# A mixer layer's projection in two passes, gate rows in its second pass, value products turned round and heads in a new order

**Profiler page.** The page is one execution under the profiler, slowest core; times in us unless marked ns, Lnnn a source line. Parts: engine busy times, 40 slices in busy tenths (PEclk is TensorE's granted clock), DMA queues, the critical chain, the costliest instruction groups (busy, mean ns, idle before and its releaser), DMA issues. The chain is left out here.

```text
span 3027.9 us, 38446 instructions
## 1 busy us (share of the span) xinstructions
PE 2776.0 (92%) x12628; PEld 2027.3 (67%) x12628; DVE 2213.0 (73%) x2320; ACT 1548.2 (51%) x1494; POOL 257.8 (9%) x214
## 2 busy tenths in 40 slices
PE   4999859699999796699999999999999999999993
PEld 2666549355555343588888888878888888888882
DVE  1111266445453686799999999999999999999995
ACT  1222112123333111477777777777777777777774
POOL 0000000000000000011111111111111111111110
PEclk7999969799999897899999999999999999999997
DMA  7122000200000313366438589969766966669993
GB/s 292 63 76 69 29 0 0 75 6 4 6 0 1 115 62 133 127 205 206 157 98 297 194 310 377 378 225 345 233 208 212 378 212 212 212 231 358 377 350 134
DMA packets 254953, 527.31 MB, mean 174 GB/s; under 512 B 26689, under 2 KB 26946, under 8 KB 252770
## 3 DMA queue, kind: packets, MB, share of 16 engines
q1 hardware_dynamic: 238112, 475.58, 43.4%
q0 software_dynamic: 13968, 50.86, 7.1%
q10 hardware_dynamic: 2834, 0.36, 0.1%
HBM read 487.92 MB, written 38.81 MB: 174 GB/s over the span
## 5 line engine op out<-in xcount | busy, mean ns | idle before, releaser
L1875 DVE TENSOR_TENSOR wl<-w,wh 128x2048 fp32r<-128x2048 f32 x580 | 1301.1, 2283 | 27.1 <-ACT wh L1823 21.2
L1823 ACT ACTIVATE wh<-w 128x2048 fp32r<-128x2048 f32 x580 | 1111.0, 1916 | 291.2 <-PE PS L1737 291.2
L1737 PE MATMUL PS<-wh,xTh 128*128 128x512 f32 x1536 | 497.7, 405 | 4.0 <-DVE wl L1875 4.0
L1737 PE MATMUL PS<-wl,xTh 128*128 128x512 f32 x1536 | 475.2, 391 | 0.0
L1737 PE MATMUL PS<-wh,xTl 128*128 128x512 f32 x1536 | 474.5, 390 | 0.0
L1737 PEld LDWEIGHTS PS<-wh,xTh 128*128 128x128 f32 x1536 | 286.0, 189 | 68.1 <-DVE wl L1875 4.9
L1737 PEld LDWEIGHTS PS<-wl,xTh 128*128 128x128 f32 x1536 | 288.7, 188 | 61.6
L1737 PEld LDWEIGHTS PS<-wh,xTl 128*128 128x128 f32 x1536 | 288.7, 188 | 61.5
L1737 PE MATMUL PS<-wh,hTh 128*128 128x512 f32 x768 | 261.7, 422 | 0.0
L436 PE MATMUL PS<-w_in,hx 128*128 128x512 f32 (+5 forms) x768 | 249.6, 483 | 1.6 <-ACT hx L298 1.6
L1737 PE MATMUL PS<-wh,hTl 128*128 128x512 f32 x768 | 241.2, 395 | 0.0
(11 more groups left out here) (333 smaller groups left out, 2821.4 us busy)
## 6 DMA issues: line engine op xcount, KB each, us to landing
w<-in_w_gu_dram SPq DMA_DIRECT2D x512, 512.0 KB, 9.3
w<-in_w_down_dram SPq DMA_DIRECT2D x256, 512.0 KB, 9.5
later_wmod<-in_w_mod_dram SPq DMA_DIRECT2D x8, 2048.0 KB, 8.0
w_in<-in_w_in_dram SPq DMA_DIRECT2D x8, 1112.0 KB, 30.7
wmod<-in_w_mod_dram SPq DMA_DIRECT2D x8, 1024.0 KB, 13.5
x<-in_x_dram SPq DMA_DIRECT2D x8, 512.0 KB, 3.3
w_out<-in_w_out_dram SPq DMA_DIRECT2D x1, 4096.0 KB, 13.0
ox<-in_x_dram SPq DMA_DIRECT2D x8, 512.0 KB, 3.7
```

Of the source, the lines that this page charges most:

```text
L1737: mm = pe.matmul(PS[:, bank + g, :], op[:, k, :], ws[slot][:, kk, g, :], start=False, stop=(last and op is xs[1]))
L1823: act.activation(wh[c % SLOTS][:, :], w[c][:, :], ACT.Copy).then_inc(s_hi, 1)
L1875: dve.tensor_tensor(wl[c % SLOTS][:, :], w[c % NW][:, :], wh[c % SLOTS][:, :].bitcast(F32), ALU.subtract).then_inc(s_lo, 1)
```

**Starting point.**

| what | value |
|---|---|
| median of three | 3035.42 us (3030.49 to 3035.45) |
| profiled execution | 3029.76 us, span 3027.9 us |
| TensorE, VectorE, ScalarE busy | 92%, 73%, 51% of the span |
| modulation stage | 0 to 48.7 us |
| projection | 48.7 to 363.3 us |
| gate rows | 363.6 to 417.3 us; TensorE's granted clock 0.50 from 380 to 420 us |
| attention, heads (760 to 1000 us) | TensorE busy 232.56 of 240 us, clock 0.99 |
| output (1000 to 1150 us) | TensorE busy 130.32, VectorE 114.69 of 150 us, clock 0.87 |
| experts, from 1234 us on | TensorE busy 90% or more in nearly all slices |

**Reference program.**

```python
hx = modulate(rms_norm(x, norm1_g), sh1, sc1); hc = modulate(rms_norm(ctx, norm1_g), csh1, csc1)
# columns of w_in: cq 384, ckv 256, k_rope 32, mq 256, mk 256, mv 512, o 512, gates 16
px, pc = split_cols(hx @ w_in, IN_SPLITS), split_cols(hc @ w_in, IN_SPLITS)
attn_x = blocked_attention(...)                    # 8 heads, 1024 queries, 1280 keys, softmax
h_lat, h_ctx = mlstm_bidirectional(lat, ctxh)      # 4 heads, chunks of 128, both directions
out_x = concatenate([attn_x, mlstm_out(h_lat, px[6], m_norm_g)], axis=-1) @ w_out
x = x + g1 * out_x
x = x + g2 * routed_ffn(modulate(rms_norm(x, norm2_g), sh2, sc2), ...)   # 32 experts, top 4
return rms_norm(x, final_norm_g)
```

**Change tried.**

- The modulation stage loads context tiles and, in chunks of 128 rows with a semaphore each, only the columns mq, mk, mv and gates (w_mixer). The rest of w_in (w_latents) is loaded during the first pass.
- The projection runs over all tiles twice. The first pass makes mq, mk, v, the gates and the later modulation rows, and keeps all ten hx; the second makes cq, ckv and the output gate. The work on gate rows is cut in pieces, one after each tile's latents in the second pass; constants are made on GpSimd. The mLSTM stage begins with its first chunk, behind an added clearing of semaphores and a barrier.
- Attention: a value product takes 128 x 128 probabilities as weights and moves the 65 columns of v, four times for a half; the transposes and copies of the result fall away. q is projected ahead of k, the maxima go in two halves to a bank of their own, and the first head's scores alternate with the value projections. The norm and gate of one mLSTM tile are done on VectorE with every head.
- Output: attn and hsum are transposed as they are; a residual may be one tile late; loops are written out; bias parts are made on GpSimd.
- w_down chunks come in one transfer, not in two halves.

```diff
-                for k in range(KD):
-                    sp.dma_start(m.w_in[:, k, :], w_in_src[k]).then_inc(s_ld, 16)
-                sp.wait_ge(s_ld, 16 * (KD + 3))
+                for t in range(TC):
+                    sp.dma_start((m.x0, m.x1)[t][:, :], csrc[t]).then_inc(m.s_x[t], 16)
+                for k in range(KD):
+                    sp.dma_start(m.wA[:, k, 0:1024], w_in_src[k][:, C_MQ:C_O]).then_inc(m.s_wA[k], 16)
+                sp.dma_start(m.wA[:, :, 1024:1040], a["w_in"].rearrange("l (k p) n -> p (l k) n", p=P)[:, :, C_G:]).then_inc(m.s_wA[KD], 16)
+                sp.wait_ge(s_ld, 16 * 3)
...
+                    if t == 1:
+                        gate_parts()
+                    elif t == 2:
+                        log_gates()
+                    elif t == 3:
+                        gate_rows()
+                        sums(0, NT // 2)
+                    elif t == 4:
+                        sums(NT // 2, NT)
+                        gd.done(dve.tensor_tensor(ra[:, :], ri[:, :], rb[:, :], ALU.subtract))
+                    elif t == 5:
+                        maxima(0, NT // 2)
+                    elif t == 6:
+                        maxima(NT // 2, NT)
+                    elif t == 7:
+                        exponents()
...
+                    if t == 8:
+                        columns(0)
+                    elif t == 9:
+                        columns(1)
...
+                for t in range(NT):
+                    u = t - TC
+                    if u >= 0:
+                        pe.wait_ge(s_ctn, t)
+                        group(t, m.wB, 0, C_Q, C_KV, s_q)
+                    elif t:
+                        pe.wait_ge(s_ctn, t)
+                    group(t, m.wB, 1, C_KV, C_MQ, s_lat)
+                    if t == 3:
+                        gate_transposes()
+                    elif t == 8:
+                        column_transposes(0, (ra, rwi))
...
+                    if t == 9:
+                        column_transposes(1, (rem, rws))
...
-                    mm = pe.matmul(PS[0:VH + 1, O0, :], v[j][:, t, :], probT[:, t, :], start=(t == 0), stop=(t == NT - 1))
+                    for q in range(NQ // 2):
+                        mm = pe.matmul(outs[:, q, :], probT[:, t, q * P:(q + 1) * P], v[j][:, t, :],
+                                       start=(t == 0 and q == 0), stop=(t == NT - 1 and q == NQ // 2 - 1), skip_group_check=True)
                     if t == NT - 1:
                         mm.then_inc(s_pv, 1)
 
-                def output_rows(h, half):
-                    pe.wait_ge(s_ov, 2 * h + (half + 1))
-                    for q in range(NQ // 2):
-                        tr = pe.transpose(PS[:, O0, q * (VH + 1):(q + 1) * (VH + 1)], oT[:, q * P:(q + 1) * P], m.ident[0:VH + 1, 0:VH + 1])
-                    tr.then_inc(s_ot, 1)
...
                 for u in range(NQ):
                     scores(0, 0, u)
-                max_rows(0)
+                    if u < NT - 5:
+                        project_v(u + 5)
+                    if u == 5:
+                        max_rows(0, 0)
+                max_rows(0, 1)
...
+                    if more:
+                        project_q(h + 1, 1 - j)
+                    for n in range(8):
+                        key_scores(h, j, n)
                     if more:
                         project_k(h + 1, 1 - j)
...
-                    before = {4: 0, 6: 1, 8: 2, 10: 3, 13: 4, 16: 5, 19: 6, 21: 7}
+                    slot = {3: 0, 7: 1, 10: 2, 13: 3, 16: 4, 18: 5, 21: 6, 25: 7}
...
+                    if t >= 2:
+                        pe.wait_ge(s_x2, t - 1)
                     project(t, j, 0)
+                    if t + 1 < TX:
+                        cat_transposes(t + 1)
                     project(t, j, 1).then_inc(s_mm, 1)
```

More of the change, by code:

```diff
@@ L217, in phase_projection @@
         wm_src = a["w_mod"].rearrange("l (k p) n -> p (l k) n", p=P)
+        w_in_src = a["w_in"].rearrange("l (k p) n -> (l k) p n", p=P)
         T = PS[:, 6:8, :].rearrange("p b n -> p (b n)")
         xsrc = a["x"].rearrange("b (t p) d -> (b t) p d", p=P)
[L220 to L232, removed]
@@ L234, in after @@
-        def after(kind):
-            return min(kind + 1, 2)
+        DIRS = ((0, 1), (32, -1))
+        ORDER = (list(range(NT)), list(range(TC - 1, -1, -1)) + list(range(NT - 1, TC - 1, -1)))
+        G0 = 3
         with nc.Block() as block:
@@ L266, in _ @@
                                  a["b_mod"][:, M_G1:].rearrange("l (u g n) -> l u g n", g=4, n=P)[:, :, g, :]).then_inc(s_bm, 16)
[L267 to L271, removed]
+                for t in range(TC, NT):
+                    u, j = t - TC, t % 2
+                    sp.wait_ge(s_xn, t - 1)
+                    sp.dma_start(xt[j][:, :], xsrc[u]).then_inc(m.s_x[j], 16)
+                    if u:
+                        sp.wait_ge(s_mu, u)
+                    sp.dma_start(wm[:, :, :], wm_src[:, :, u * 512 + M_G1:u * 512 + M_G1 + 512]).then_inc(s_wm, 16)
+                    if u < KD // 2:
+                        for k in range(2 * u, 2 * u + 2):
+                            sp.dma_start(m.wB[:, k, 0:C_MQ], w_in_src[k][:, 0:C_MQ]).then_inc(s_wB, 16)
+                            sp.dma_start(m.wB[:, k, C_MQ:], w_in_src[k][:, C_O:C_G]).then_inc(s_wB, 16)
+                    if u:
+                        store(u - 1, 1 - j)
@@ L302, in _ @@
                 act.preload_act_table_set("natural_log_exp_and_others")
[L303 to L312, removed]
-                    if x:
-                        act.wait_ge(s_g0, t - TC + 1)
+                x_stats(0)
@@ L316, in tile @@
+                for t in range(NT):
+                    x = t >= TC
+                    if x:
+                        act.wait_ge(s_q, t - TC + 1)
                         act.wait_ge(s_ctn, t)
[L317 to L320, removed]
+                        chain.done(act.activation(junk[:, 0:QL], PS[:, 0, 0:QL], ACT.Square, accum_out=st[:, 1:2]))
+                        rstd(st[:, 1:2], st[:, 5:6], QL, s_qr)
+                    act.wait_ge(s_lat, t + 1)
+                    if t:
@@ L369, in hx_copy @@
                                                 m.cols[:, sh + k:sh + k + 1], ALU.mult, ALU.add)
                     ins.then_inc(s_hxd, 1)
[L372 to L382 removed]
+                x_norm(0)
@@ new lines, in _ @@
+                hx_copy(0)
+                for t in range(NT):
+                    u, j = t - TC, t % 2
+                    if t + 1 < NT:
+                        x_norm(t + 1)
+                        hx_copy(t + 1)
+                    if u >= 0:
+                        if u == 0:
+                            dve.wait_ge(s_bm, 64)
+                        dve.wait_ge(s_mk, u + 1)
+                        if u >= 2:
+                            dve.wait_ge(s_ms[j], 16 * (u // 2))
+                        dve.tensor_tensor(mrow[j][:, :], mraw[:, :], bm[:, u, :], ALU.add).then_inc(s_mr, 1)
+                    dve.wait_ge(s_kv, t + 1)
+                    dve.tensor_copy(m.mk[:, t, :], PS[:, 2, 0:256])
+                    dve.tensor_copy(m.vaug[:, t, 0:2, 0:MV], PS[:, 2, 256:512].rearrange("p (h n) -> p h n", h=2)).then_inc(s_ekv, 1)
@@ new lines, in _, with chunk @@
+                gd = Chain(dve, s_gd)
+                fb = gg[:, :, :].rearrange("p t (q d r) -> p t q d r", q=2, d=2)[:, :, :, :, 0:MH]
+                g4 = m.g16[:, :, :].rearrange("p t (d q h) -> p t d q h", d=2, q=2)
+                f4 = gab[:, :, :].rearrange("p t (d h) -> p t d h", d=2)
+                l4 = gln[:, :, :].rearrange("p t (d h) -> p t d h", d=2)
+                def chunk(r, d, t):
+                    p0, step = DIRS[d]
+                    return r[p0:p0 + MH, t * P:(t + 1) * P][:, ::step]
@@ new lines, in last, with c3, gate_parts @@
+                def last(r, d, t):
+                    p0, step = DIRS[d]
+                    e = t * P + (P - 1 if step == 1 else 0)
+                    return r[p0:p0 + MH, e:e + 1]
+                def c3(r):
+                    return r[:, :].rearrange("p (t n) -> p t n", n=P)
+                def gate_parts():
+                    dve.wait_ge(s_evg, NT)
+                    dve.wait_ge(s_cst, 1)
+                    bias = m.bgates[:, :].rearrange("p (a n) -> p a n", a=1).to_broadcast([P, NT, 16])
+                    gd.done(dve.tensor_tensor(m.g16[:, :, :], m.g16[:, :, :], bias, ALU.add))
+                    for d in range(2):
+                        dve.tensor_copy(fb[:, :, 0, d, :], g4[:, :, d, 0, :])
+                        gd.done(dve.tensor_scalar(fb[:, :, 1, d, :], g4[:, :, d, 1, :], 0.0, None, ALU.min))
+                        gd.done(dve.scalar_tensor_tensor(out=f4[:, :, d, :], in0=g4[:, :, d, 1, :], scalar=-1.0, in1=g4[:, :, d, 1, :],
+                                                         op0=ALU.mult, op1=ALU.max))
+                    dve.sem_inc(s_fa, 1)
@@ new lines, in log_gates, with gate_rows @@
```

(227 more changed lines are left out.)

740 lines of the change are left out of this document (319 added, 421 removed).

**Forecast.** TensorE, busy 92% of the span, was taken to bound the kernel; 18 + 44 + 12 + 0 + 26 - 4 = 96 us off 3035 gives 2939 us. Likeliest 2940 us, 8 in 10 between 2915 and 2972.

**Effect.** The kernel now needs 3.5% less time.

The changed kernel takes 2928.24 us (median of four, 2926.87 to 2928.39) beside 3035.15 us before: a ratio of 0.965, 95% interval 0.9633 to 0.9667, 107 us less. Its profiled execution took 2926.87 us, span 2925.0 us.

What follows compares the result with a forecast made beforehand.

Steps and rivals of the forecast that it cites:

- Gate rows: Seam between last latent copy and first weighted key: 54 us of gate rows move beneath the second pass, net 44 us.
- 4 for the context tiles: Second pass: the context tiles' latents have no work beside them, small losses of 4 us.
- the 8 us allowed for what stays: At the seam, second group of column transposes, its copies and a new barrier stay, about 8 us.
- Start: Modulation to projection: loading only the mixer's columns, chunk by chunk, takes out about 18 us.
- Attention's prologue: Before attention's first key score: five value projections hidden between first head's scores, 1.75 us each; with earlier maxima, 12 us.
- The earlier maxima: Attention's prologue: first maxima come earlier; together with the five hidden value projections, 12 us.
- Attention's heads: TensorE full; 160 turned value products cost 6 us more, dropped transposes return about as much: no change.
- The forecast's strongest way to the other side: Attention: turned products hide neither weight load nor issue, 1.6 us each, costing 110 us, 3049 us; slower given 0.03.
- Output: Output stage: residual wait and clock loss go, gate work moves into attention's VectorE slack, shorter start: 26 us.
- Experts: Expert stage, over half of TensorE's busy span, should stay as it is.

**Why the prediction was right.**

The change made the kernel 107 us faster, where 96 were forecast: 2928.2 us against 2940, within the range of 2915 to 2972. The main cause was forecast, but that the sum came so close is in part luck: two terms were too large (the start by 9.8 us, the output stage by 2.1), three too small (the gate rows with the second pass by 6.8, attention's prologue by 10.5, its heads by 5.5), and a loss of 4.8 us in the mLSTM chunks was no term at all.

- **Gate rows: right, and the main cause.** The 54.0 us between the projection's last copy and the mLSTM's first weighted key, in which TensorE mostly waited for VectorE's scans, became 3.2 us; the projection grew by 4.0. Forecast were 44 us less 4 for the context tiles, whose latents have no work beside them; measured were 46.8 net. Of the term for this seam, the 8 us allowed for what stays was mis-sized: 3.2 us stay. The 4 us have their wait in the trace, where TensorE is idle for 2.3 us behind each of the two context tiles' latents. With the gate rows put back behind the second pass, all else changed, the kernel took 2971.9 us, 43.7 us more than with them beneath it; by the traces 41.7 us of it lie there, 44.4 us more between the two stages and 2.7 less in the projection. So hiding the gate rows beneath the second pass, for which VectorE had the time, is the largest single part of the 107 us.
- **Start: the step that failed.** The forecast let the projection start once the modulation's results are there (29.75 us), about 18 us earlier. It started 8.2 us earlier, at 40.5. The stage also waits for two small rope tables: the second, issued at 4.4 us on ScalarE's queue, lands 35.7 us later, while the DMA engines carry the stage's large loads, and SyncE's last wait of 13.8 us is for it. With that wait moved to the tables' first use the projection began at 30.4 us and the time was 2922.4 us, 5.8 us less. In the kernel before, this wait was hidden by the larger one for w_in, which ended at 48.7 us; there the table landed after 27.2 us, at 31.4. By that trace it would have cost the forecast only some 2 us, but with the new loads it landed 8.7 us later. Why it was later was not tested. The Trainium skill, "DMA: Bandwidth & Descriptors", section "Issuing engines are not separate DMA queues", says that transfers from different issuing engines share the same 16 DMA engines and interleave; the landing after 35.7 us agrees.
- **Attention's prologue: right in kind, half in size.** 12 us were forecast, 22.5 came. Hiding five value projections between the first head's scores was taken for 1.75 us each, 8.8 in all. With all ten placed ahead of the scores, the prologue was 10.8 us longer: the 8.8 us, and some 2 us more because the clock fell; steps between scores were then 3.02 us at a granted clock of 0.5, in place of 2.44 us at 1.00 with a projection in each wait. The earlier maxima had the rest of the forecast, some 3 us. In the trace with all ten ahead, what is left of the gain is 11.7 us against the kernel before: 3.4 us up to the first projection, ahead of which row constants no longer stand; 4.0 us from there to the first score, with q, three value projections and k in this order, where TensorE waits 1.7 us in place of 4.6; 0.7 us in the scores; and 3.6 us from the row transposes to the first key score, half of the row transposes having gone earlier and a wait of 2.6 us behind them being gone. The lengths are measured; which part of the edit makes each is read from the traces and was not tested one by one.
- **Attention's heads: no change was forecast, 5.5 us came.** The term that was mis-sized is the turned product, taken for 0.94 us against 0.90, 6 us in all; four of them take 3.50 us from start to start, and four of the old ones took 3.52. So the transposes and copies that fall away are a clear gain. Alone on the kernel before, the turned product gave 8 us by the medians (ratio 0.9982, 0.9967 to 0.9997); in its trace the attention stage is 6.2 us shorter. The forecast's strongest way to the other side, 1.6 us a product, did not occur: it took 0.875 us.
- **mLSTM: forgotten.** Its chunks do the same work and took 4.8 us more. TensorE's clock is at 0.50 from the first chunk until about 392 us in the changed kernel, 30 us of the chunks; before it was so until about 437 us, 20 us of them. Ten more microseconds at half the clock are worth about the 4.8 us. The short seam is not the reason: with the gate rows put back, and so a seam of 47.6 us, the slow part still lasted 29 us and the chunks took 128.8 us against 129.2. What made the clock rise later than before stays open.
- **Output: right in kind, a little too large.** 26 us were forecast, 23.9 measured. The wait for the residual, 14.5 us in all before, is gone; TensorE's busy time fell by 11.3 us, as its clock rose from 0.85 to 0.90 over the stage; the first projection starts 10.7 us after the stage does in place of 12.8. New waits of 0.9 us a tile take part of it back. No run put back any of this stage's edits, so their shares are read from the traces alone. The stage also varies by itself: it took 196.4 and 193.9 us in the two traces where it is as before, and 172.5 to 177.5 us in the four where it is changed, so the gain is between 16 and 24 us.
- **Experts: right.** 1762.0 us both times; w_down in whole transfers changed nothing that shows.

**What to carry to other kernels.**

A serial chain on one engine between two stages costs its full length while the other engines wait; look for an earlier loop in which that engine is idle most of each turn and cut the chain in pieces, one a turn, even if the loop must be split so that its inputs come first. When a large load is taken off a stage's end, look at every other load that the stage waits for: the last of them to land sets the new end, and it may land later than it did before (here at 40.1 us in place of 31.4). And work put in TensorE's waits can be worth more than its own length where the waits would have dropped its clock: here 10.8 us for 8.8 us of products.

**What was not expected of the hardware.**

The clock falls in the output stage without a long idle time. Timeline of the changed kernel, the same 16 products in two tiles:

```profile
981.11 7.11 PE L1436 MATMUL PS<-w_out,catT 128*128 128x512 f32 x16
...
999.50 8.80 PE L1436 MATMUL PS<-w_out,catT 128*128 128x512 f32 x16
```

Busy times and granted clock of the same kernel around them (stretch, length, then PE, PEld, DVE, ACT, POOL busy, clock, DMA share, GB/s):

```profile
977.50:997.50 20.00, 18.46 (x73) 10.28 (x71) 8.10 (x17) 3.27 (x8) 0.00 (x0) 1.00 0.25 80
...
997.50:1017.50 20.00, 19.20 (x64) 10.20 (x64) 7.40 (x16) 2.56 (x7) 0.00 (x0) 0.91 0.23 79
```

Ahead of both lie the same 3.7 us of transposes and narrow router products with 0.9 us idle, yet one group starts slow (8.80 us) and the other doesn't (7.11). That happened in 3 tiles of this trace and in 5 of each of three others with the same output stage (gate rows put back, tables not waited for, value projections first). Two more slow groups at 1.7 us each are most of the step from 172.5 to about 177 us. It is also why a variant's time can be off by some us that its edit didn't cause. What decides it is not shown.

VectorE is slowed while GpSimd does its bias work. In the changed kernel's timeline, the residual addition and the squaring of one column, in the first tile with what GpSimd does meanwhile, and in a later tile:

```profile
945.49 1.64 POOL L1333 TENSOR_TENSOR bias_f<-bias_f,bhi 96x768 f32<-96x768 f32 x1
...
945.88 2.32 DVE L1401 TENSOR_TENSOR x<-x,ox 128x1024 f32<-128x1024 f32 x1
...
950.08 1.43 DVE L1373 TENSOR_TENSOR xst<-xst 128x1 f32<-128x1 f32 x1 [0.50 <-ACT xst L1363]
...
1060.00 1.22 DVE L1401 TENSOR_TENSOR x<-x,ox 128x1024 f32<-128x1024 f32 x1
...
1063.09 0.16 DVE L1373 TENSOR_TENSOR xst<-xst 128x1 f32<-128x1 f32 x1 [0.50 <-ACT xst L1363]
```

2.32 us against 1.22, and 1.43 against 0.16, while the product with an operand in PSUM just ahead took 1.22 and 1.21 us. GpSimd's last bias work ends at 971.6 us; the two tiles ahead of that show the longer times, the six behind it do not, and in the kernel before, with no GpSimd work there, the addition took 1.22 us in the first tile. The Trainium skill, "SBUF — State Buffer", section "Who interferes with whom", says that a VectorE instruction with two SBUF inputs contends with a GpSimd instruction that reads SBUF; this trace agrees. TensorE waited for none of it here.
